# Mixture-of-experts block: VectorE turns the blocks in squares of 32 x 32, and each expert matrix is one transfer of 2 MB in runs of 16 KB

## The chip, the cores and the metric

The kernel runs on 1 core of one Trainium2 chip. The metric is the device time in microseconds (us), from the start of the program to its end, as the median of several runs. Besides the plain runs there is one profiled execution, whose trace all the rows below come from.

## The reference, cut to what matters

The reference is one decoder block on 1024 tokens of width 1024, all in float32: a pooling branch and a convolution branch over a shared projection, an output projection with a layer norm, a mixture of 32 experts of which each token uses two, a second norm, a gated per-layer embedding and a third norm. The change touches only the experts:

```python
def grouped_expert_ffn(hf, expert, weights, w_gate, w_up, w_down):
    ...
    def block_ffn(args):
        xblk, e = args
        return (jax.nn.silu(xblk @ w_gate[e]) * (xblk @ w_up[e])) @ w_down[e]

    yb = lax.map(block_ffn, (xb, block_expert)).reshape(P, D)
    y = jax.ops.segment_sum(yb * buf_w[:, None].astype(yb.dtype), buf_tok, num_segments=T + 1)
    return y[:T]
```

w_gate and w_up are 1024 x 512 for each expert and w_down is 512 x 1024, so each of the three matrices has 2 MiB, and the 32 experts have 201 MB. They are all read once from the chip's memory.

## The kernel before

**Stages.** The program has three stretches. Until about 330 us the two branches and the output projection run. From about 362 us to 883 us the experts run. After that the outputs of the experts are gathered, and the last norms and the embedding gate run.

**Blocks.** The kernel sorts the 2048 assignments (1024 tokens, 2 experts each) by expert and cuts each expert's rows into blocks of 32 tokens (BT = 32). The routing of these inputs, computed from the reference, gives 79 blocks. In the order in which the kernel takes the experts (v = 0 to 31) they have 1, 2, 1, 2, 1, 6, 1, 2, 2, 2, 4, 2, 2, 6, 1, 3, 1, 3, 2, 2, 2, 7, 2, 3, 1, 4, 1, 2, 1, 4, 3, 3 blocks. The last three experts have 4, 3 and 3.

**One block.** GpSimd gathers 128 pieces of 1 KB (32 tokens, four quarters of their row) by an indirect DMA into hblk, copies them to hcur (`block_in`, L743 to L751), and issues the next gather. In hcur partition 32 j + m holds quarter j of token m. TensorE turns hcur with two transposes against the identity (`h_block`, L1589), VectorE copies the result from PSUM to hTb (L1299). `gate_up` (L1596) then runs 32 matmuls, which the trace shows as 64 records: 8 chunks of the contraction by 4 column groups of 32. ScalarE takes the silu of the gate half (L941), VectorE multiplies by the up half (L1304, gact), TensorE turns the product (`turn_product`, L1612), and ScalarE copies it to aT (L945). `down` (L1617) runs 16 matmuls, shown as 32 records. ScalarE copies the output to yb[b] (`act_y`, L949) and issues four DMAs of 32 KB to y_dram (`store_y`, L957). There are two buffers yb, so the copy of one block waits until the stores of the block two before it have landed (L954).

**Order on TensorE.** A block's down matmuls run one block late: gate_up(n), two transposes of the next tokens, down of block n-1, transpose of the product of block n, gate_up(n+1). The experts are written out one after the other, each with a branch around a loop for its second and later blocks (L1642).

**Weights.** There are four slots for an expert's weights (SLOTS = 4; gu_w for gate and up, wd_w for down). SyncE issues the transfers. `piece` (L469) moves half a matrix, 1 MiB, as 4 KB runs: for gate and up a run is two rows of 512 columns, for down it is one row of 1024 columns. The first four experts are loaded by hand around the end of the projection, the last four pieces of these after the tables are ready (L514 to L520). Then `next_expert` (L522) issues six pieces for each of the other 28 experts. Before each it waits until the piece three before it has landed (IN_FLIGHT = 3), before the first it waits for the gate_up of the expert four before (gu_done), and before the down pieces for that expert's down (down_done). After the last piece SyncE loads the weights of the embedding gate, one transfer after the other (L551 to L556), and GpSimd turns the first four chunks of these into the high parts (L763 to L765) before it gathers the outputs of the experts (`gather_y`, L726, at L769).

**Queues.** The weights and everything else that SyncE issues use DMA queue q1, ScalarE's stores of y use q10, GpSimd's gathers use q0, and the fetching of instructions uses q8. All of them run on the core's 16 DMA engines.

Of the kernel before, what the change touches and what calls it, by code (L numbers as in the profile page):

```python
# [8 lines left out]
def build_block(nc, x, p, w_in, w_pool_mix, pool_scale, w_dw, b_dw, conv_ln_g, conv_ln_b, w_out,  # L9
# [48 lines left out]
    with ctx:  # L58
# [116 lines left out]
        hTb = scratch("hTb", [P, KQ, NQ, BT])  # L175
        sg = scratch("sg", [P, FQ])
        gact = scratch("gact", [P, FQ])
        aT = scratch("aT", [P, NQ, BT])
# [159 lines left out]
        hbt_done = sem("hbt_done")  # L338
# [4 lines left out]
        at_done = sem("at_done")  # L343
# [83 lines left out]
        def _(sp):  # L427
# [37 lines left out]
            wg_v = w_gate[0].rearrange("(g e) (h j q c) f -> e g h q j (c f)", g=NG, h=2, j=2, q=P)  # L465
            wu_v = w_up[0].rearrange("(g e) (h j q c) f -> e g h q j (c f)", g=NG, h=2, j=2, q=P)
            wd_v = w_down[0].rearrange("(g e) (h j q) d -> e g h q j d", g=NG, h=2, q=P)

            def piece(v, s, m, turn=0):  # L469

                e, g = NG_TURN * turn + v // NG, v % NG
                if m < 4:
                    dst = gu_w[s][:, m % 2, m // 2 * KH:(m // 2 + 1) * KH, :].rearrange("q (j c) f -> q j (c f)", j=2)
                    src = (wg_v, wu_v)[m % 2][bass.ds(e, 1), g, m // 2, :, :, :]
                else:
                    dst = wd_w[s][:, (m - 4) * KF // 2:(m - 3) * KF // 2, :]
                    src = wd_v[bass.ds(e, 1), g, m - 4, :, :, :]
                sp.dma_start(dst, src.rearrange("a q j n -> (a q) j n")).then_inc(part_in[s][m], 16)
# [36 lines left out]
            sp.wait_ge(hbt_done, 1)  # L515
# [5 lines left out]

            def next_expert(v, turn):  # L522
# [3 lines left out]
                for m in range(6):  # L526
# [5 lines left out]
                    if m >= IN_FLIGHT:  # L532
                        sp.wait_ge(part_in[s][m - IN_FLIGHT], 16 * (r + 1))
                    elif s:
                        sp.wait_ge(part_in[s - 1][m + 6 - IN_FLIGHT], 16 * (r + 1))
                    else:
                        sp.wait_ge(part_in[SLOTS - 1][m + 6 - IN_FLIGHT], 16 * r)
                    piece(v, s, m, turn)
# [64 lines left out]
        def _(pool):  # L603
# [139 lines left out]
            def block_in(n, b, i, first=False):  # L743

                pool.wait_ge(gath[b], 16 * (i + 1))
                if not first:
                    pool.wait_ge(hbt_done, n)
# [43 lines left out]
        def _(act):  # L791
# [151 lines left out]
            def act_at(n):  # L943
                act.wait_ge(at_done, n + 1)
                nc.scalar.activation(aT[:, :, :].rearrange("q j m -> q (j m)"), bank(2)[:, 0:P], CP).then_inc(at_ready, 1)  # L945

# [10 lines left out]
            def store_y(n, b):  # L957
                act.wait_ge(y_ready, n)
# [771 lines left out]
```

## Time and profile before

| | us |
|---|---|
| median of 3 runs | 1055.26 |
| lowest and highest | 1055.13, 1056.27 |
| the profiled execution, its own time | 1050.56 |
| its span, first to last instruction | 1048.5 |
| first gate_up of the experts starts | 361.87 |
| last down of the experts starts | 880.89 |
| busy: TensorE matmul / VectorE / ScalarE / GpSimd | 973.3 / 429.5 / 270.0 / 318.7 |
| moved by DMA | 275.40 MB, mean 263 GB/s |
| mean granted TensorE clock | 0.973 of full speed |

The profiled execution took 1050.56 us, 0.4% less than the median. 2.1 us of it lie outside the span. The page cuts the span in 40 slices of 26.2 us, in which a digit 9 means busy for 90% or more. The expert stretch is slices 15 to 34.

### The profile page before, as it was taken

The numbers are of one execution on the slowest core, as the hardware profiler recorded it, in microseconds if no ns is written. First come the engines' busy times: TensorE is split into PE (matmuls) and PEld (weight loads), VectorE is DVE, ScalarE is ACT, GpSimd is POOL, SyncE is SP. The second block draws the span as 40 slices with busy tenths as digits, with TensorE's granted clock in tenths as the row PEclk, the third lists the DMA queues.
The fourth block names the chain that finished last, engine by engine and source line by source line (L and its number), as shares of the span: only waits on it lengthen the run. The fifth ranks groups of instructions, "written<-read, shape, count | busy, mean of one in ns | idle before, by whom it ended". The sixth has DMA issues, their size and how long they took to land.

```text
span 1048.5 us, 25155 instructions
## 1 busy us (share of the span) xinstructions
PE 973.3 (93%) x9877; PEld 641.6 (61%) x9877; DVE 429.5 (41%) x703; ACT 270.0 (26%) x481; POOL 318.7 (30%) x374
## 2 busy tenths in 40 slices
PE   5999999799998779999999989999988999899996
PEld 4887777378886445555555545555545555487774
DVE  4299999954544400101001000001000003899864
ACT  4246354521111010111111111111111112465652
POOL 3096594800000221222222212222212224323531
PEclk7999999899997999999999999999999999999998
DMA  8211500662039599999999999999999997823111
GB/s 239 81 41 41 181 1 20 234 236 92 40 138 408 225 383 401 404 405 406 406 404 403 406 404 400 402 405 403 407 407 387 409 351 253 306 79 130 66 53 48
DMA packets 96829, 275.40 MB, mean 263 GB/s; under 512 B 11500, under 2 KB 35112, under 8 KB 96688
## 3 DMA queue, kind: packets, MB, share of 16 engines
q1 hardware_dynamic: 74768, 246.43, 60.3%
q0 software_dynamic: 6624, 17.29, 5.0%
q10 hardware_dynamic: 15360, 10.51, 3.1%
q8 instruction: 66, 1.08, 0.4%
q14 instruction: 11, 0.09, 0.0%
HBM read 257.66 MB, written 23.07 MB: 268 GB/s over the span
## 4 chain that ended last, share of the span: by engine, by line
PE 45%; DMA 32%; DVE 17%; issue 4%; ACT 1%; POOL 1%; SPq 0%; ACTq 0%; POOLq 0%; DVEq 0%
DMA wd_w<-in_w_down_dram 14%; PE ps L1605 12%; DMA gu_w<-in_w_gate_dram 10%; PE ps L380 7%; PE ps L382 7%; PE ps L381 7%; PE ps L1624 6%; DVE ps L1108 6%; DMA gu_w<-in_w_up_dram 3%; DMA wcs<-in_w_in_dram 2%; DMA xh<-h_dram 1%; PE ps L1593 1%; DVE xh L1361 1%; PE ps L1543 1%; DVE yt L1363 1%
## 5 line engine op out<-in xcount | busy, mean ns | idle before, releaser
L1605 PE MATMUL ps<-gu_w,hTb 128*32 128x256 f32 x5056 | 297.7, 386 | 22.4 <-issue 20.7
L1605 PEld LDWEIGHTS ps<-gu_w,hTb 128*32 128x32 f32 x5056 | 170.9, 111 | 122.9 <-issue 34.1
L1304 DVE TENSOR_TENSOR gact<-sg,ps 128x128 f32<-128x128 f32 x79 | 22.7, 287 | 467.6 <-ACT sg L941 467.6
L1624 PE MATMUL ps<-wd_w,aT 128*32 128x256 f32 x2528 | 152.9, 382 | 0.0
L716 POOL COPY gidx<-gtab 128x1 int32 (+1 forms) x82 | 15.1, 184 | 357.8 <-PE ps L1593 318.6
L1108 DVE SCALAR_TENSOR_TENSOR ps<-uT,prm,ps 128x512 f32<-128x512 f32 x184 | 122.3, 747 | 0.0
L721 POOL DMA_INDIRECT hblk<-h_dram,gidx x82 | 84.0, 1024 | 71.3 <-POOL hcur L749 68.7
L1624 PEld LDWEIGHTS ps<-wd_w,aT 128*32 128x32 f32 x2528 | 74.7, 109 | 50.3 <-ACT aT L945 0.8
L941 ACT ACTIVATE sg<-ps 128x128 f32<-128x128 f32 x81 | 22.4, 277 | 290.4 <-PE ps L1605 286.4
L380 PE MATMUL ps<-xTh,wch 128*128 128x512 f32 x192 | 78.0, 406 | 2.5 <-DVE wcl L1046 2.5
L381 PE MATMUL ps<-xTl,wch 128*128 128x512 f32 x192 | 75.4, 392 | 0.0
L382 PE MATMUL ps<-xTh,wcl 128*128 128x512 f32 x192 | 75.3, 392 | 0.0
L955 ACT ACTIVATE yb<-ps 128x256 f32<-128x256 f32 x80 | 30.6, 383 | 162.1 <-PE ps L1624 159.0
L1405 PE MATMUL ps<-ident 128*128 128x512 f32 x126 | 60.3, 633 | 1.5 <-POOL ident L613 1.5
L380 PE MATMUL ps<-wgh,yTh 128*128 128x512 f32 x128 | 51.2, 400 | 3.7 <-ACT sg L990 3.7
L380 PE MATMUL ps<-woh,mh 128*128 128x512 f32 x128 | 52.2, 407 | 0.0
L382 PE MATMUL ps<-woh,ml 128*128 128x512 f32 x128 | 50.6, 395 | 0.0
L381 PE MATMUL ps<-wol,mh 128*128 128x512 f32 x128 | 50.6, 395 | 0.0
L381 PE MATMUL ps<-wgl,yTh 128*128 128x512 f32 x128 | 50.1, 392 | 0.0
L689 POOL TENSOR_TENSOR acc<-acc,prod 128x1024 f32<-128x1024 f32 x20 | 47.8, 2392 | 7.2 <-ACT prod L857 5.5
L382 PE MATMUL ps<-wgh,yTl 128*128 128x512 f32 x128 | 50.0, 390 | 0.0
L1593 PEld LDWEIGHTS ps<-ident,hcur 128*128 128x128 f32 x160 | 25.1, 206 | 35.2 <-issue 32.5
(225 smaller groups left out, 1278.0 us busy)
## 6 DMA issues: line engine op xcount, KB each, us to landing
wd_w<-in_w_down_dram SPq DMA_DIRECT2D x64, 1024.0 KB
gu_w<-in_w_gate_dram SPq DMA_DIRECT2D x64, 1024.0 KB, 8.4
gu_w<-in_w_up_dram SPq DMA_DIRECT2D x64, 1024.0 KB, 8.8
y_dram<-yb ACTq DMA_DIRECT2D x320, 32.0 KB
wcs<-in_w_in_dram SPq DMA_DIRECT2D x12, 512.0 KB, 4.3
xh<-in_x_dram SPq DMA_DIRECT2D x4, 1024.0 KB, 9.9
wor<-in_w_out_dram SPq DMA_DIRECT2D x4, 1024.0 KB, 8.1
xh<-in_x_dram SPq DMA_DIRECT2D x2, 2048.0 KB, 8.4
```

The lines of the kernel that those rows point to most:

```text
L380: nc.tensor.matmul(dst, ah, bh, start=first, stop=False)
L381: nc.tensor.matmul(dst, ah, bl, start=False, stop=False)
L382: return nc.tensor.matmul(dst, al, bh, start=False, stop=last)
L689: nc.gpsimd.tensor_tensor(acc2[:, :], acc2[:, :], prod[n % 3][:, :], ADD).then_inc(prod_used, 1)
L721: nc.gpsimd.indirect_dma_start(out=hblk[b][:, :], out_offset=None, in_=h_dram, in_offset=bass.IndirectOffsetOnAxis(ap=gidx[b][:, 0:1], axi ...
L955: nc.scalar.activation(yb[b][:, :], bank(3)[:, 0:DQ], CP).then_inc(y_ready, 1)
L1108: V.scalar_tensor_tensor(acc, src, prm[:, i, j:j + 1], acc, MUL, ADD).then_inc(conv_step[th], 1)
L1304: V.tensor_tensor(gact[:, :], sg[:, :], bank(0)[:, FQ:2 * FQ], MUL).then_inc(gact_ready, 1)
L1405: ins = T.matmul(bank(b), ident[:, :], ident[:, :].unsqueeze(1).broadcast_to([P, 4, P]), start=True, stop=True)
L1593: ins = T.transpose(bank(1)[:, c * P:(c + 1) * P], hcur[:, :].rearrange("t (q c) -> t c q", c=KQ)[:, c, :], ident[:, :])
L1605: ins = T.matmul(ps[j * BT:(j + 1) * BT, 0, 0:2 * FQ].rearrange("q (a n) -> q a n", a=2), hTb[:, k % KQ, k // KQ, :], gu_w[s][:, :, k, j * ...
L1624: ins = T.matmul(ps[j * BT:(j + 1) * BT, 3, 0:DQ], aT[:, k, :], wd_w[s][:, k, j * DQ:(j + 1) * DQ], start=(k == 0), stop=(k == KF - 1))
```

## The change

- VectorE turns both operands of the matmuls, without TensorE and without PSUM: `transpose` works on squares of 32 x 32 inside groups of 32 partitions. Both the copies by which VectorE and ScalarE emptied PSUM (L1299, L945) and the three TensorE transposes of a block are gone.
- Such squares leave the contraction in another order: partition q of hTb holds rows 8 q to 8 q + 7 of the width of 1024, and partition q of aT holds rows 4 q to 4 q + 3 of the 512. The weights are therefore laid out in their own row order, `(q c)`: partition q takes eight consecutive rows of gate and up (16 KB) and four consecutive rows of down (16 KB).
- From the fifth expert on a new function `whole` moves a matrix as one transfer of 2 MiB in 16 KB runs. Two transfers are in flight. The first four experts keep halves of 1 MiB, now in runs of 8 KB.
- TensorE's waits change: gate_up waits for gact_ready (PSUM bank 0 has been read), and down waits for y_ready (bank 3 has been copied). Gate_up of the fifth expert and later waits for both whole matrices before its first matmul. VectorE waits for down_done of the block before it writes aT.
- GpSimd's next copy to hcur waits for VectorE's transpose (hbt_ready) instead of TensorE's.

```diff
+            wg_v = w_gate[0].rearrange("(g e) (q h c) f -> e g h q (c f)", g=NG, h=2, q=P)
...
+            wd_v = w_down[0].rearrange("(g e) (q h c) d -> e g h q (c d)", g=NG, h=2, q=P)
...
+            def whole(v, s, m, turn):
+
+                e, g = NG_TURN * turn + v // NG, v % NG
+                if m < 4:
+                    dst = gu_w[s][:, m, :, :].rearrange("q c f -> q (c f)")
+                else:
+                    dst = wd_w[s][:, :, :].rearrange("q c d -> q (c d)")
+                src = {0: wgw_v, 1: wuw_v, 4: wdw_v}[m][bass.ds(e, 1), g, :, :]
+                sp.dma_start(dst, src.rearrange("a q n -> (a q) n")).then_inc(part_in[s][m], 16)
...
-                for m in range(6):
+                for m, before in ((0, 1), (1, 4), (4, 0)):
                     if m == 0:
                         sp.wait_ge(gu_done, sp_end)
                     if m == 4:
                         sp.wait_ge(down_done, sp_end)
 
-                    if m >= IN_FLIGHT:
-                        sp.wait_ge(part_in[s][m - IN_FLIGHT], 16 * (r + 1))
+                    if m == 4:
+                        sp.wait_ge(part_in[s][before], 16 * (r + 1))
                     elif s:
-                        sp.wait_ge(part_in[s - 1][m + 6 - IN_FLIGHT], 16 * (r + 1))
+                        sp.wait_ge(part_in[s - 1][before], 16 * (r + 1))
...
-                    piece(v, s, m, turn)
+                    whole(v, s, m, turn)
...
-            def act_at(n):
-                act.wait_ge(at_done, n + 1)
-                nc.scalar.activation(aT[:, :, :].rearrange("q j m -> q (j m)"), bank(2)[:, 0:P], CP).then_inc(at_ready, 1)
...
             def h_block(n):
-                dve.wait_ge(hbt_done, n)
-                V.tensor_copy(hTb[:, :, :, :].rearrange("q c j m -> q (c j m)"), bank(1)[:, 0:DQ]).then_inc(hbt_ready, 1)
+                dve.wait_ge(hc_ready, n)
+                V.transpose(hTb[:, :, :], hcur[:, :].rearrange("q (i k) -> q k i", k=KC)).then_inc(hbt_ready, 1)
...
+            def turn_product(n):
+
+                dve.wait_ge(gact_ready, n + 1)
+                V.transpose(aT[:, :, :], gact[:, :].rearrange("q (i k) -> q k i", k=KF)).then_inc(at_ready, 1)
...
+            with dve.Fori(1, dve_blocks) as n:
+                dve.wait_ge(gu_done, n + 1)
                 h_block(n + 2)
+                dve.wait_ge(at_ready, n)
+                product(n)
+                dve.wait_ge(down_done, n)
+                turn_product(n)
...
-            def h_block(n):
-
-                pe.wait_ge(hc_ready, n)
-                for c in range(KQ):
-                    ins = T.transpose(bank(1)[:, c * P:(c + 1) * P], hcur[:, :].rearrange("t (q c) -> t c q", c=KQ)[:, c, :], ident[:, :])
-                ins.then_inc(hbt_done, 1)
-
             def gate_up(n, s, r):
 
                 pe.wait_ge(hbt_ready, n + 1)
...
-                            pe.wait_ge(part_in[s][m + 2 * (k // KH)], 16 * (r + 1))
+                            if r == 0 or k == 0:
+                                pe.wait_ge(part_in[s][m + 2 * (k // KH)], 16 * (r + 1))
+                    if k == 0 and not isinstance(n, int):
+                        pe.wait_ge(gact_ready, n)
...
-                                       hTb[:, k % KQ, k // KQ, :],
+                                       hTb[:, k, :],
...
                 pe.wait_ge(at_ready, n)
+                pe.wait_ge(y_ready, n)
```

The order of instructions moves at three places. The first is TensorE in the loop over an expert's second and later blocks (gu_w_50 and wd_w_52 to wd_w_53 are slots of the ring). Before:

```order
L1605 MATMUL ps<-gu_w_50,hTb 32x256 [waits part_in1_1,part_in1_0,hbt_ready]
L1605 MATMUL ps<-gu_w_50,hTb 32x256 x15
L1605 MATMUL ps<-gu_w_50,hTb 32x256 [waits part_in1_3,part_in1_2]
L1605 MATMUL ps<-gu_w_50,hTb 32x256 x15
L1591 REGISTER_ALU
L1593 MATMUL ps<-ident,hcur 128x128 [waits hc_ready]
L1593 MATMUL ps<-ident,hcur 128x128
L1624 MATMUL ps<-wd_w_52,aT 32x256 [waits part_in0_4,at_ready]
```

And after:

```order
L1624 MATMUL ps<-gu_w_50,hTb 32x256 [waits part_in1_1,gact_ready,part_in1_0,hbt_ready]
L1624 MATMUL ps<-gu_w_50,hTb 32x256 x31
L1638 MATMUL ps<-wd_w_53,aT 32x256 [waits part_in1_4,y_ready,at_ready]
L1638 MATMUL ps<-wd_w_53,aT 32x256 x15
L1653 REGISTER_ALU
```

The transposes have left TensorE's row, gate_up waits once and for more, and down waits for y_ready as well.

The second place is VectorE's loop over the blocks. Before:

```order
L1304 TENSOR_TENSOR gact<-sg,ps 128x128 [waits silu_ready]
L1298 REGISTER_ALU
L1299 COPY hTb<-ps 128x256 [waits hbt_done]
L1302 REGISTER_ALU
L1302 COMPARE_AND_BRANCH
```

And after:

```order
L1305 REGISTER_ALU [waits gu_done]
L1306 STREAM_TRANSPOSE hTb<-hcur 128x256 [waits hc_ready]
L1310 TENSOR_TENSOR gact<-sg,ps 128x128 [waits silu_ready,at_ready]
L1315 STREAM_TRANSPOSE aT<-gact 128x128 [waits gact_ready,down_done]
L1322 REGISTER_ALU
L1322 COMPARE_AND_BRANCH
```

VectorE turns the next tokens ahead of the product instead of copying them behind it, and gets a third instruction that waits for the down matmuls.

The third place is SyncE's queue for one expert of the ring. Before:

```order
L478 DMA gu_w_50<-in_w_gate_dram 128x2x1024
L478 DMA gu_w_50<-in_w_up_dram 128x2x1024 [waits part_in0_4]
L478 ISA [waits part_in0_5]
L478 DMA gu_w_50<-in_w_gate_dram 128x2x1024
L478 DMA gu_w_50<-in_w_up_dram 128x2x1024 [waits part_in1_0]
L478 DMA wd_w_53<-in_w_down_dram 128x2x1024 [waits part_in1_1,down_done]
L478 DMA wd_w_53<-in_w_down_dram 128x2x1024 [waits part_in1_2]
```

And after:

```order
L532 ISA [waits part_in0_1,gu_done]
L532 DMA gu_w_50<-in_w_gate_dram 128x4096
L532 DMA gu_w_50<-in_w_up_dram 128x4096 [waits part_in0_4]
L532 DMA wd_w_53<-in_w_down_dram 128x4096 [waits part_in1_0,down_done]
```

Six issues of two short runs for each partition have become three of one long run, and each waits for the transfer two before it.

## Rows read from the trace of the kernel before

**Rows 1.** The page: DMA's busy share and what it moved, in 40 slices.

```profile
DMA  8211500662039599999999999999999997823111
GB/s 239 81 41 41 181 1 20 234 236 92 40 138 408 225 383 401 404 405 406 406 404 403 406 404 400 402 405 403 407 407 387 409 351 253 306 79 130 66 53 48
```

**Rows 2.** SyncE's own waits over the whole span: line, what it waited for, total, times, longest.

```profile
SPq L478 <- DMA wd_w<-in_w_down_dram: 132.7, 55, 4.0
...
SPq L478 <- PE ps L1624: 0.4, 1, 0.4
```

**Rows 3.** Timeline of SyncE, 361 to 876 us: start, length, line, what, count.

```profile
382.86 2.93 SPq L478 DMA_DIRECT2D wd_w<-in_w_down_dram  x2
...
819.59 0.37 SPq L478 DMA_DIRECT2D gu_w<-in_w_gate_dram  x1
...
847.36 3.44 SPq L478 DMA_DIRECT2D wd_w<-in_w_down_dram  x2
851.57 22.25 SPq L555 DMA_DIRECT2D wgr<-in_w_ple_gate_dram  x4
```

**Rows 4.** Timeline of TensorE, 385 to 883 us: one block, two idle times, the end.

```profile
393.61 5.35 PE L1605 MATMUL ps<-gu_w,hTb 128*32 128x256 f32 x64 [3.89 <-issue]
...
603.31 1.93 PE L1624 MATMUL ps<-wd_w,aT 128*32 128x256 f32 x32
605.18 0.33 PE L1614 MATMUL ps<-ident,gact 128*128 128x128 f32 x1
605.44 3.66 PE L1605 MATMUL ps<-gu_w,hTb 128*32 128x256 f32 x64
609.03 0.50 PE L1593 MATMUL ps<-ident,hcur 128*128 128x128 f32 x2
609.46 1.93 PE L1624 MATMUL ps<-wd_w,aT 128*32 128x256 f32 x32
...
818.36 3.66 PE L1605 MATMUL ps<-gu_w,hTb 128*32 128x256 f32 x64 [1.10 <-issue]
...
873.88 3.66 PE L1605 MATMUL ps<-gu_w,hTb 128*32 128x256 f32 x64
```

**Rows 5.** Timeline of the end of the experts, 876 to 889 us, all engines.

```profile
881.30 2.02 POOL L765 CAST wph<-wpr 128x1024 fp32r<-128x1024 f32 x2 [6.59 <-DMA wpr<-in_w_ple_proj_dram]
...
882.75 6.70 PE L1405 MATMUL ps<-ident 128*128 128x512 f32 x15
...
883.26 4.01 POOL L765 CAST wgh<-wgr 128x1024 fp32r<-128x1024 f32 x2
```

**Rows 6.** Chain that ended last, 871 to 905 us: start, length, what.

```profile
885.48 2.43 DMA y_dram<-yb
```

**Rows 7.** Timeline, 603 to 604 us: VectorE behind one gate_up.

```profile
603.32 0.29 DVE L1304 TENSOR_TENSOR gact<-sg,ps 128x128 f32<-128x128 f32 x1 [5.54 <-ACT sg L941]
603.53 0.42 DVE L1299 COPY hTb<-ps 128x256 f32<-128x256 f32 x1
```

**Rows 8.** DMA view, 420 to 850 us: queue, packets, MB, share; issues, size.

```profile
q1 hardware_dynamic: 40778, 157.20, 91.3%
q10 hardware_dynamic: 12709, 8.69, 6.3%
...
y_dram<-yb ACTq DMA_DIRECT2D x265, 32.0 KB
```

**Rows 9.** DMA view, 60 to 100 us: w_in chunks in 512 B runs.

```profile
q1 hardware_dynamic: 4160, 2.10, 18.0%
```

**Rows 10.** DMA view, 108 to 124 us: one w_in chunk and a copy of x to y_dram.

```profile
DMA packets 1121, 4.74 MB, mean 296 GB/s; under 512 B 32, under 2 KB 1056, under 8 KB 1056
...
q1 hardware_dynamic: 1120, 4.72, 82.7%
```

**Rows 11.** Stretches: us, busy of each engine (x instructions), granted clock, DMA share, GB/s.

```profile
393.60:396.60 3.00, 2.99 (x32) 1.99 (x36) 0.00 (x0) 0.00 (x0) 0.00 (x0) 0.53 1.04 397
```

**Rows 12.** DMA view, 640 to 642.5 us: a time when y is being stored.

```profile
q1 hardware_dynamic: 218, 0.84, 83.4%
q10 hardware_dynamic: 184, 0.13, 15.4%
```

## What I predicted, and from what

> **What bounds the kernel now.** I read the page first. Its DMA line stands at 9 and its GB/s line at about 404 from slice 16 to slice 30 [rows 1], and in the table above TensorE is busy for 973.3 us of 1048.5. So two resources are nearly full in the expert stretch and the page alone doesn't decide between them. SyncE's own waits do: it waits 132.7 us for down pieces to land, 55 times, and only once, for 0.4 us, for TensorE to free a slot [rows 2]. The stream of weights is thus never held back by the compute. Its pace comes from SyncE's timeline: the first down piece of the fifth expert goes out at 382.86 and that of the last at 847.36, 27 experts in 464.5 us or 17.20 us for each [rows 3].
>
> Next I asked how far TensorE is from that pace. In the timeline one block is gate_up 605.44 to 609.03 (3.59), two transposes to 609.46 (0.43), a down of 1.87 and one transpose of 0.26, together 6.15 us [rows 4]. There are 79 blocks for 32 experts, 2.47 each, so TensorE needs 15.2 us for an expert on average and the DMA 17.2. But the experts are uneven, and the last three have 10 blocks. Gate and up of the first of these three have landed at 819.6 (SyncE then issues the next piece [rows 3]); their gate_ups begin at 818.36 and run on without an idle time to the end at 882.75 [rows 4, 5]. So the end of the experts is the stream up to about 820 us, and then TensorE for ten blocks.
>
> A second path ends at almost the same time. When the last weights are issued, SyncE loads the weights of the embedding gate, four times 1 MB and wpr, one behind the other (from 851.57, for 22 us) [rows 3]. wpr lands at 881.30, and GpSimd casts for 2.02 and 4.01 us, to 887.27 [rows 5]. The last y lands at 885.48 + 2.43 = 887.91 [rows 6]. Only then does GpSimd gather the outputs. The two paths are 0.6 us apart. That decides what the compute part of the change can bring by itself.
>
> **The change, part by part.**
>
> TensorE loses 0.43 + 0.26 us in each block, so a block costs 3.59 + 1.87 = 5.46 us. What takes the transposes' place is on VectorE. No row shows a transpose there. The nearest rows are its copy of the same 128 x 256 numbers out of PSUM, 0.42 us, and the product over 128 columns, 0.29 us [rows 7]. I take these two values, and three times as much (1.3 and 0.9 us) as the upper bound; the lower one is nothing. Cover: the next gate_up needs hTb and gact 1.87 us (the down matmuls) after the end of gate_up. hTb would be there after 0.15 + 0.42, and gact, which is now queued behind that transpose, after about 0.15 + 0.42 + 0.29 + 0.1 = 0.96 us. At the upper bound it is 0.15 + 1.3 + 0.29 + 0.1 = 1.84, just hidden. aT is turned after the down matmuls, and the 3.59 us of the next gate_up hide it at either bound. Behind the wait for down_done nothing is queued on VectorE but the next round, which needs a gate_up that has just begun. GpSimd's copy to hcur waits for VectorE's turn at 0.6 us instead of the 0.43 of TensorE; it is needed 5 us later. The new waits for gact_ready and y_ready were implied before by the order on TensorE and ScalarE, and cost nothing.
>
> On the path these 0.69 us count ten times, in the last ten blocks: 6.9 us. If nothing else changed, the second path (GpSimd's casts, 887.27) would be late next, and only 0.6 us would be left of them.
>
> The stream is what moves both paths. I price a DMA packet from two rows. From 420 to 850 us the queue q1 had 40778 packets, 157.20 MB, for 91.3% of 16 engines [rows 8]: 0.913 x 16 x 430 us / 40778 = 154.0 ns for a mean of 3855 B. From 60 to 100 us it had 4160 packets of 505 B for 18.0% [rows 9]: 27.7 ns. The line through both has 0.0377 ns for a byte and 8.7 ns for a packet. An expert's 6.29 MB are 1536 packets of 4 KB and become 384 of 16 KB. 1152 packets fewer x 8.7 ns / 16 engines = 0.63 us for an expert, 17.20 to 16.57. For 28 experts: 17.6 us. The first four experts' 8 KB runs fall before or at the start of the stream; 512 packets fewer there are 0.3 us, which I leave out.
>
> Bounds of this term. Nothing, if the packets wait for the memory and not for their own start. Below nothing: the only long packets in the trace are 64 of 64 KB in the copy of x to y_dram. They took 0.827 x 256 us less the 1056 short ones at 27.7 ns = 182 us, or 2.85 us each [rows 10]. By that a 16 KB run costs 712 ns, against 8.7 + 618 = 626 by the line and 653 for four of today's, so an expert would take 24 x (712 - 653) ns = 1.4 us more, 40 us in all. I take the line, as the copy also writes to the chip's memory and the weights don't. The row of the stream itself is the nearest one.
>
> The Trainium skill, "DMA: Bandwidth & Descriptors", section Bandwidth, has single loads of 1 MB at 341 GB/s and of 16 MB at 425 GB/s. By that, an estimate, the stream would go from 404 to 425 GB/s, 0.85 us less for an expert or 24 us in all, where the rows give 17.6. Here 1 MB pieces already reach 404 [rows 1], since three are in flight.
>
> In flight there are two transfers of 2 MB for three of 1 MB. When one lands, 2 MB are still queued either way, 5 us of work, and the issue takes 0.4 us. No gap, cost nothing; if the cover were gone it would be the latency of a load, about 2 us at each of 84 transfers. Gate_up now waits for both whole matrices where it could start on the first halves. Only where TensorE waits for the stream does that cost: once on the path, before the last three experts, 1.2 us (818.36 against 819.6).
>
> Sum for TensorE's path: both matrices of the third last expert land at 819.6 - 26 x 0.63 = 803.2. TensorE is idle for several us before, and such an idle time has a price: after 3.89 us of it one gate_up took 5.35 instead of 3.66 us [rows 4], with a granted clock of 0.53 in its first 3 us [rows 11], which is the level of 1.2 GHz. That is 1.7 us. Then 9 x 5.46 = 49.1 to the start of the last gate_up, and from there 882.75 - 873.88 = 8.87 less 0.69, 8.2 us. End at 862.2, y landed 5.2 later, 867.4. Sum for the second path: 887.27 - 17.6 = 869.7. The second is the later one, so GpSimd gathers 887.91 - 869.7 = 18.2 us earlier. Everything behind is untouched and moves with it. Against the profiled execution's own time: 1050.56 - 18.2 = 1032.4, with a span of 1030. The median of the runs lies 4.7 us above the profiled one, so I forecast 1055.26 - 18.2 = **1037 us**.
>
> **The rivals.**
>
> *The stores of y queue behind long runs.* An engine of the DMA serves its queues in turn. In 2.5 us of storing, 184 packets of y stood beside 218 of weights [rows 12], about one for one. A block has four stores, so 265 are 66 blocks, and 12709 / 66 = 192 packets a block, 12 for each engine [rows 8]. If each has to let one 16 KB packet pass, it costs 12 x (0.626 + 0.034) = 7.9 us for a block, where today it is 12 x 0.19 = 2.3. ScalarE may copy a block only when the stores of the block two before have landed, and down now waits for the copy. The point from which this decides is 16.57 / 2.47 = 6.7 us for a block. Worst case: while the stream runs, 16.57 / 7.9 = 2.1 blocks pass for each expert, the other 0.37 take 2.0 us in which the stream stands still because the slots are full, 18.6 us for an expert or 39 more than now: 1094. Best case: a y packet waits for at most one weight packet, there are only 24 of these for an expert against 29.6 of y, and each pause of the stream empties both buffers, so nothing is lost: 1037. For: the near equality of 184 and 218. Against: the counts don't show that every y packet waits. If a quarter go right behind another one, a block costs 9 x 0.626 + 0.4 = 6.0 us, less than 6.7. Between its ends I put its middle at 1058, nearer to the better one, since the pauses come once an expert. This is the rival that ends slower than before.
>
> *A whole share in one turn.* If an engine finished its share of a transfer before it changed queue, the wait would be 8 x 0.626 = 5.0 us, four times a block, 20 us for each block and over 1000 us in all. Today's shares of 16 packets would then cost 4 x 2.6 = 10.4 us a block, more than the 6.15 that blocks take, and the counts show the two queues mixed [rows 12]. So it gets 1 in 100. The Trainium skill, "DMA: Bandwidth & Descriptors", section on queues, rings and completion order, has each engine drain a packet of some 9 to 17 descriptors before it switches; by it this rival would hold, and the trace speaks against it.
>
> *The stream doesn't gain.* Then the second path keeps its place: 1055.26 - 0.6 = 1055, no change, although TensorE saves 79 x 0.69 = 54 us of busy time.
>
> *Long runs are slower,* as the 64 KB row has it: 1055 + 40 = 1095.
>
> **How the numbers follow.** Forecast as summed: 0.56, with a range of its own of 1035 (TensorE's path limits at 887.91 - 867.4 = 20.5) to 1043 (6 ns for a packet). The y queue holds back: 0.24, of which 0.08 still end faster, 0.05 the same and 0.11 slower. No gain of the stream: 0.10, the same. Long runs slower: 0.07. The rest, a whole share in one turn, a clock that stays low, a VectorE transpose far above its bound: 0.03, slower. A measurement of this kernel can tell 0.2%, 2 us, from no change. Faster 0.64, same 0.15, slower 0.21. The range from 1033 to 1068 leaves out the 64 KB case, the upper part of the y case, and the rest, somewhat under 2 in 10.
>
> **What would show it.** Right: q1 with under 13,000 packets in the same stretch, pace of SyncE's down issues 16.6 us, wgr first issued near 834, GpSimd's first gather near 870.5, TensorE with several idle times of 3 to 10 us that end with a DMA of gu_w. TensorE's block 5.46 us wherever it doesn't wait. Wrong: ScalarE's copy of yb waiting for the DMA of y_dram in the middle of the stretch, or SyncE waiting for gu_done, would be the y queue. A pace of 17.2 or more with DMA at 9 would be the stream without gain. A gate_up waiting for VectorE would be a transpose above 1.3 us.

## The result, and the profile after

| | before | after |
|---|---|---|
| median, us | 1055.2 (4 runs) | 1067.25 (4 runs) |
| lowest and highest | 1047.23, 1056.27 | 1065.56, 1069.48 |
| span of the profiled execution | 1048.5 | 1067.6 |

The change made the kernel slower, by 12 us: the ratio is 1.0136, with a 95% interval of 1.0096 to 1.0175. The forecast was 1037 us. The time lies inside the range, on the side to which I had given 0.21.

The page of the changed kernel, DMA's share and GB/s in 40 slices (compare [rows 1]):

```profile
DMA  8211501551049599999999699996999975733111
GB/s 237 78 40 41 177 1 50 226 226 70 39 180 413 223 397 423 424 421 411 418 423 402 270 416 407 420 423 244 409 419 422 419 281 187 264 125 128 65 44 55
```

Two things stand in these rows. Undisturbed slices of the expert stretch move 402 to 424 GB/s, most of them over 415, where before they moved 400 to 407: the long runs do what they should. But the slices with 270 and 244 have no counterpart before. Something stops the stream. The waits between 420 and 860 us say what (engine, line, what it waited for, total, times, longest):

```profile
DVE hTb L1306 <- PE ps L1624: 246.4, 64, 11.0
ACT yb L963 <- DMA y_dram<-yb: 211.8, 53, 6.5
...
PE ps L1624 <- DVE gact L1310: 49.1, 43, 2.2
```

SyncE's own waits in the same stretch:

```profile
SPq L532 <- PE ps L1624: 28.8, 3, 15.1
```

ScalarE waits 53 times for the stores of y, and this stretch has some 62 blocks. In the kernel before there was no such row. SyncE waited 0.4 us for TensorE there [rows 2] and now 28.8 us: 12.6, 15.1 and 1.1. ScalarE's timeline shows the rhythm in between (start, length, queue or engine, line, what, idle before it and its releaser):

```profile
500.43 0.38 ACT L963 ACTIVATE yb<-ps 128x256 f32<-128x256 f32 x1 [4.71 <-DMA y_dram<-yb]
500.97 1.82 ACTq L968 DMA_DIRECT2D y_dram<-yb  x4
...
507.12 0.38 ACT L963 ACTIVATE yb<-ps 128x256 f32<-128x256 f32 x1 [3.67 <-DMA y_dram<-yb]
...
594.25 0.38 ACT L963 ACTIVATE yb<-ps 128x256 f32<-128x256 f32 x1 [4.02 <-DMA y_dram<-yb]
```

Fourteen copies stand from 500.43 to 594.25, each released by a landed store: 93.8 / 13 = 7.2 us for a block, whatever TensorE could do. They are the last of a row of 24 such copies that begins at 426.40. SyncE's timeline at the end of this row of blocks:

```profile
577.90 0.33 SPq L532 DMA_DIRECT2D gu_w<-in_w_up_dram  x1
583.43 0.33 SPq L532 DMA_DIRECT2D wd_w<-in_w_down_dram  x1
601.33 0.33 SPq L532 DMA_DIRECT2D gu_w<-in_w_gate_dram  x1
```

Issues normally follow each other after 5.5 us; the last one here comes after 17.9. All four slots are full and the stream stands. With nothing to compete with, the stores land at once, and ScalarE's next copy, at 596.84, waits for nothing. This is the first of the two holes; the second has an issue at 726.30 and the next at 746.66. The queues from 420 to 850 us (packets, MB, share of 16 engines):

```profile
q1 hardware_dynamic: 10674, 155.49, 86.1%
q10 hardware_dynamic: 11791, 8.06, 5.9%
```

q1 has 10674 packets for 40778 before, each 0.861 x 16 x 430 us / 10674 = 555 ns.

The stream is not all that is late. GpSimd gathers the outputs of the experts only when the last y has landed, with its casts long done:

```profile
854.33 0.33 SPq L532 DMA_DIRECT2D wd_w<-in_w_down_dram  x1
...
911.39 1.03 POOL L742 DMA_INDIRECT yp<-y_dram,ypos  x1 [7.32 <-DMA y_dram<-yb]
```

When the last down matrix is issued at 854.33, 12 copies to yb are still to come, and 57 us pass until the gather; in the kernel before it was 41 (847.36 to 888.84).

### The profile page after: what moved, and what is told of

It reads as the page before. It is cut to its first block, busy times and chain, and to the rows that moved or that the text cites. A ratio compares the mean times of both kernels' runs of the same rounds, so it can differ in the third digit from the quotient of the medians.

```text
span 1067.6 us, 24543 instructions
## 1 busy us (share of the span) xinstructions
PE 922.0 (86%) x9634; PEld 646.5 (61%) x9634; DVE 481.8 (45%) x782; ACT 256.1 (24%) x401; POOL 316.0 (30%) x374
## 3 DMA queue, kind: packets, MB, share of 16 engines
q1 hardware_dynamic: 38096, 246.43, 57.1%
## 4 chain that ended last, share of the span: by engine, by line
PE 39%; DMA 31%; DVE 17%; issue 5%; ACTq 4%; ACT 2%; POOL 0%; SPq 0%; POOLq 0%; DVEq 0%
DMA y_dram<-yb 30%; PE ps L1624 9%; PE ps L378 7%; PE ps L380 7%; PE ps L379 7%; DVE ps L1114 6%; ACTq L968 4%; PE ps L1638 4%; DMA wcs<-in_w_in_dram 2%; PE ps L1566 1%; ACT yb L963 1%; DVE xh L1384 1%; DVE yt L1386 1%; DVE diag L1083 1%; PE ps L1428 1%
## 5 line engine op out<-in xcount | busy, mean ns | idle before, releaser
L1624 PE MATMUL ps<-gu_w,hTb 128*32 128x256 f32 x5056 | 304.2, 391 | 79.1 <-DVE gact L1310 51.2
L1624 PEld LDWEIGHTS ps<-gu_w,hTb 128*32 128x32 f32 x5056 | 192.4, 113 | 186.2 <-issue 113.9
L1306 DVE STREAM_TRANSPOSE hTb<-hcur 128x256 f32<-128x256 f32 x80 | 52.1, 651 | 310.4 <-PE ps L1624 305.5
L1638 PE MATMUL ps<-wd_w,aT 128*32 128x256 f32 x2528 | 155.2, 381 | 19.9 <-issue 19.5
L1638 PEld LDWEIGHTS ps<-wd_w,aT 128*32 128x32 f32 x2528 | 93.2, 110 | 73.4 <-issue 38.6
```

Of the source, the lines that this page charges most:

```text
L1306: V.transpose(hTb[:, :, :], hcur[:, :].rearrange("q (i k) -> q k i", k=KC)).then_inc(hbt_ready, 1)
L1624: ins = T.matmul(ps[j * BT:(j + 1) * BT, 0, 0:2 * FQ].rearrange("q (a n) -> q a n", a=2), hTb[:, k, :], gu_w[s][:, :, k, j * FQ:(j + 1) * FQ],
L1638: ins = T.matmul(ps[j * BT:(j + 1) * BT, 3, 0:DQ], aT[:, k, :], wd_w[s][:, k, j * DQ:(j + 1) * DQ], start=(k == 0), stop=(k == KF - 1))
```

## The experiments

Each run was timed beside the kernel before on the same chip, and its ratio is to that kernel. The first four ask about run length and the y queue.

**r8k_1mb.** `piece` and the six transfers for an expert stay, so weights move in halves of 1 MB and 8 KB runs.

```diff
-                for m, before in ((0, 1), (1, 4), (4, 0)):
+                for m in range(6):
...
-                    whole(v, s, m, turn)
+                    piece(v, s, m, turn)
```

> The changed kernel, but every weight transfer is half a matrix (1 MB) in runs of 8 KB and three are in flight, as SyncE did before; VectorE's turns stay. Theory (each packet of y lets one weight packet pass): a turn costs 0.31 us in place of 0.61, a block's stores 12 x 0.35 = 4.2 us, less than the 5.2 to 5.5 us of a block, so ScalarE's wait for the DMA of y_dram falls from 212 us to under 20 us and the time to 1040 to 1048. Rival (the loss comes from VectorE's turns or from TensorE's new waits): nothing of that is changed, so 1060 or more with the same idle times.

Measured: 1043.03 us, ratio 0.9903 (0.9871 to 0.9936), faster than both kernels. There is no wait for y_dram; ScalarE waits for TensorE, as it should. From 500 to 800 us:

```profile
q1 hardware_dynamic: 15345, 111.73, 90.1%
```

That is 282 ns for a mean of 7281 B; the line of the prediction gives 8.7 + 274.5 = 283. The pace is (841.78 - 384.60) / 27 = 16.93 us for an expert.

**r4k_1mb.** The same with 4 KB runs, 8 KB apart in the matrix.

```diff
+            wg4 = w_gate[0].rearrange("(g e) (q j h c) f -> e g h q j (c f)", g=NG, h=2, j=2, q=P)
...
+                    src = (wg4, wu4)[m % 2][bass.ds(e, 1), g, m // 2, :, :, :]
```

> As r8k_1mb, but in runs of 4 KB in the ring (each 1 MB transfer takes every second 4 KB of a partition's 16 KB). This is the computing half of the change with the packets of before. Theory of the y queue: no wait for y_dram, pace of the stream 17.2 us for an expert as before, TensorE faster but the second path (loads of the gate's weights, GpSimd's casts) keeps the end: 1053 to 1056. If 8 KB runs bring the stream nothing, this is as fast as r8k_1mb. Rival (VectorE's turns): 1060 or more.

Measured: 1065.01 us, ratio 1.0114 (1.0075 to 1.0154), 9 us above the range I had given, where the rival of VectorE's turns stood. The y queue didn't bind here: there is no wait for y_dram. The pace was (862.44 - 387.97) / 27 = 17.57 us. vec_only below shows that the turns on VectorE are not the cause.

**y_half and y_quarter.** The changed kernel with two of the four stores of a block, and with one, so that half and three quarters of the experts' output are left out.

```diff
-                for j in range(NQ):
+                for j in range(2):
```

> As y_quarter, but two of the four stores are made (half of the experts' output is missing). Theory of the y queue: 6 packets per engine and block, 6 x 0.64 = 3.9 us, still under a block's 5.2 us: almost no wait for y_dram, 3 to 10 us above y_quarter. If the wait were one of latency that any store has, it would fall in proportion to the bytes: about half of the 212 us would be left, and the time near 1055.

> The changed kernel with 16 KB runs, but only the first of the four stores of each block is made, so three quarters of the experts' output are never written (y_dram is filled with copies of x early, and the result is not the reference's). Theory of the y queue: 3 packets of y per engine and block in place of 12, 2 us, no wait for y_dram left; the time comes to the forecast of 1037, or some us less, since y's own bytes are gone too (6% of the DMA's time, up to 20 us). Rival (VectorE, TensorE's waits): above 1055.

Measured: y_half 1026.96 us, ratio 0.9737 (0.9693 to 0.9781); y_quarter 1021.12 us, 0.9679 (0.9639 to 0.972). In y_half, with half of the packets of y, the wait for them is not half of 211.8 us but nearly nothing:

```profile
ACT yb L964 <- DMA y_dram<-yb: 1.5, 1, 1.5
```

So y's stores decide from a point on, and that point is passed somewhere between 6 and 12 packets for an engine and block.

The next four take the parts apart.

**vec_only.** VectorE's turns alone; `piece` and its views of the weights are those of before, so that the weights' rows don't belong to the rows of hTb.

```diff
-            wg_v = w_gate[0].rearrange("(g e) (q h c) f -> e g h q (c f)", g=NG, h=2, q=P)
+            wg_v = w_gate[0].rearrange("(g e) (h j q c) f -> e g h q j (c f)", g=NG, h=2, j=2, q=P)
```

> One part alone: VectorE turns the blocks as in the changed kernel, but the weights move word for word as in the kernel before (pieces of 1 MB in 4 KB runs, each piece one gapless stretch of the chip's memory, three in flight). The rows of the weights then don't belong to the rows of hTb, so the output isn't the reference's; the work is the same. Theory: the turns on VectorE cost nothing and bring nothing while the stream sets the pace, and what made r4k_1mb 10 us slower is its source: 4 KB read, 4 KB left out. Then the pace is 17.2 us for an expert, as before, the loads of the embedding gate and GpSimd's casts end last as before, and the time is 1052 to 1057 us. Rival: the turns themselves slow the stream or the blocks (VectorE reads hcur while GpSimd and the DMA write near it; TensorE idles more and gets a lower clock). Then the time is that of r4k_1mb, 1062 to 1068 us, with a pace of 17.5.

Measured: 1052.65 us, ratio 0.999 (0.9962 to 1.0019), pace (852.62 - 387.32) / 27 = 17.23. The turns bring nothing by themselves and cost nothing; this held. From 420 to 850 us gate_up never waits for gact there. r4k_1mb differs in its source and in one more thing, that gate_up waits for all four pieces; which of them cost its 0.34 us for an expert was not told apart.

**r16k_1mb.** 16 KB runs, but 1 MB in a transfer: 64 partitions each.

```diff
+                    dst = gu_w[s][h * (P // 2):(h + 1) * (P // 2), m % 2, :, :].rearrange("q c f -> q (c f)")
```

> The changed kernel with 1 MB transfers again, three in flight, but still in 16 KB runs: a piece is 64 of the 128 partitions. It takes the length of a run and the size of a transfer apart. Theory: the length of the run decides, since a packet of y lets one packet of weights pass. Then ScalarE waits for the stores of y as in the changed kernel (about 200 us between 420 and 860 us) and the time is 1060 to 1072 us. Rival: the 2 MB in one transfer, or two in flight instead of three, is what holds the stores back. Then ScalarE hardly waits for y and the time is near that of r8k_1mb, 1040 to 1048 us.

Measured: 1452.25 us, ratio 1.3764 (1.3698 to 1.3829). It answers another question than the one put. The DMA view from 500 to 800 us:

```profile
DMA packets 10418, 66.76 MB, mean 223 GB/s; under 512 B 2944, under 2 KB 6047, under 8 KB 6699
...
q1 hardware_dynamic: 4631, 60.67, 91.1%
q10 hardware_dynamic: 4652, 3.18, 5.9%
```

The engines are as busy as ever and move half: 944 ns for a mean packet of 13.1 KB, where the line gives 503. Transfers that write 64 neighbouring partitions run at half the rate here. The Trainium skill, "SBUF — State Buffer", section "Door 1: The DMA port swizzle", has partitions 0 to 63 behind eight of the sixteen ports, and 64 to 127 behind the other eight; the 223 GB/s beside some 420 agree.

The run still says something on the y queue. The two queues moved 4652 and 4631 packets, one for one, and a turn was dearer. A packet of y takes 61 ns here, so 12 turns are 12 x (0.944 + 0.061) = 12.1 us. The 24 copies to yb from 512.84 to 796.92, each released by a landed store, are 12.35 us apart.

**y_one.** One store of 128 KB for a block in place of four.

```diff
-                for j in range(NQ):
-                    act.dma_start(y_blocks[bass.ds(n - 1, 1), j, :, :].rearrange("a m n -> (a m) n"),
-                                  yb[b][j * BT:(j + 1) * BT, :]).then_inc(y_stored[b], 16)
+                act.dma_start(y_blocks[bass.ds(n - 1, 1), :, :, :].rearrange("a j m n -> (a j) m n"),
+                              yb[b][:, :]).then_inc(y_stored[b], 16)
```

> The changed kernel with one store of 128 KB for a block of y in place of four of 32 KB. The same bytes in the same 128 packets of 1 KB, but one packet of bookkeeping for an engine instead of four: 9 packets for an engine and block instead of 12. Theory: the stores take turns with 16 KB packets, so a block needs 9 x 0.59 = 5.3 us instead of 12 x 0.59 = 7.1; the point from which it decides was worked out as 16.6 / 2.47 = 6.7 us. Then ScalarE's wait for y falls from 212 us to under 40 us and the time to 1025 to 1040 us. Rival: not the number of turns but the bytes of y, or the writing to the chip's memory beside long reads, is slow. Then nothing changes, 1062 to 1070 us.

Measured: 1199.71 us, ratio 1.141 (1.1352 to 1.1468), far off both expectations. Its DMA view from 500 to 800 us, and ScalarE's timeline:

```profile
q10 hardware_dynamic: 4323, 4.29, 4.3%
...
y_dram<-yb ACTq DMA_DIRECT2D x33, 128.0 KB
```

```profile
511.93 0.38 ACT L963 ACTIVATE yb<-ps 128x256 f32<-128x256 f32 x1 [10.92 <-DMA y_dram<-yb]
...
531.76 0.38 ACT L963 ACTIVATE yb<-ps 128x256 f32<-128x256 f32 x1 [18.07 <-DMA y_dram<-yb]
```

4323 / 33 = 131 packets a store: 128 of data and only about 4 of bookkeeping, one for each engine that takes part. So four engines carried 33 packets each. 33 x 0.59 = 19.5 us, and the two copies stand 19.8 us apart. That holds while the stream runs. In between it stands (SyncE waits 180 us for TensorE from 420 to 860 us) and stores land sooner, so that a block takes 300 / 33 = 9.1 us on average. My edit was bad, and the price of the turns is what it shows. The Trainium skill, "DMA: Bandwidth & Descriptors", section "Why a DMA increments its semaphore by 16 and not by 1", lets the largest number up to 16 that divides the slowest dimension on both sides choose the engines; here these are 4 and 128, so 4, and the trace agrees.

**r8k_plefree.** r8k_1mb with the loads of the embedding gate issued at once.

```diff
-                if c:
-
-                    sp.wait_ge(ple_in, 16 * c)
```

> r8k_1mb (8 KB runs, 1 MB pieces) without the wait that lets each load of the embedding gate start only when the one before has landed. Its trace has those loads from 845.6 to 875.7 us, then 6 us of casts on GpSimd, and the gather of the outputs at 881.8, while the last down of the experts begins at 866 us. Theory: the loads are the last to end. All at once they need 6 MB at 0.41 MB/us = 15 us, the casts end near 868 and the last y lands near 873, so the gather comes about 8 us sooner: 1034 to 1038 us. Rival: the loads at full rate hold back the last stores of y and gathers of tokens, so that TensorE's path ends later by as much: 1040 to 1045 us.

Measured: 1034.77 us, ratio 0.9827 (0.9782 to 0.9872); the theory held. GpSimd's timeline of r8k_1mb:

```profile
875.69 2.02 POOL L763 CAST wph<-wpr 128x1024 fp32r<-128x1024 f32 x2 [13.78 <-DMA wpr<-in_w_ple_proj_dram]
```

and that of r8k_plefree:

```profile
869.62 2.02 POOL L760 CAST wph<-wpr 128x1024 fp32r<-128x1024 f32 x2 [4.81 <-DMA wpr<-in_w_ple_proj_dram]
```

The casts begin 6.1 us earlier, although TensorE's last down is 2.9 us later in this execution (869.02 for 866.13).

**vec_only_plefree and before_plefree.** The same three lines taken out of vec_only and of the kernel before.

> vec_only (VectorE turns, weights moved word for word as before, so the output isn't the reference's) without the wait that lets each load of the embedding gate start only when the one before has landed. It tests the step that TensorE's shorter blocks are worth 6.9 us in the last ten blocks but are hidden by the second path, the loads of the embedding gate and GpSimd's casts. vec_only took 1052.65 us; in its trace TensorE's last down begins at 871 and GpSimd's casts end near 892. Theory: with that path out of the way the gain shows, 1043 to 1047 us. Rival: the second path doesn't bind, or its loads at full rate slow TensorE's path as much: 1050 to 1055 us.

> The kernel before, only without the wait that lets each load of the embedding gate start when the one before has landed. It is the control for vec_only_plefree (1043.66 us, ratio 0.9918). Theory, as the prediction read the end of the experts: TensorE's path and the loads and casts end within 0.6 us of each other, so freeing the loads alone brings at most 1 us: 1050 to 1054 us against 1052.5, and the 9 us of vec_only_plefree need both the shorter blocks and the free loads. Rival: the loads alone were late, by more than the profiled execution shows, and the shorter blocks bring nothing: 1043 to 1047 us.

Measured: vec_only_plefree 1043.66 us, ratio 0.9918 (0.9888 to 0.9947); before_plefree 1052.91 us, 0.9998 (0.997 to 1.0026). Free loads alone bring nothing, short blocks alone bring nothing (vec_only), both together 9.0 us by the medians of vec_only and vec_only_plefree (7.6 by their ratios). That is what two paths that end together look like. In before_plefree the casts end at 881.6, and GpSimd then waits for the last y:

```profile
890.82 1.03 POOL L727 DMA_INDIRECT yp<-y_dram,ypos  x1 [9.25 <-DMA y_dram<-yb]
```


**mix_d16 and mix_g16.** r8k_plefree with 16 KB runs for down alone, and for gate and up alone.

```diff
+            ORDER = [(0, piece), (1, piece), (2, piece), (3, piece), (4, whole)]
+            LAG = 3
```

> r8k_plefree with the down matrix alone as one transfer of 2 MB in 16 KB runs; gate and up stay halves of 1 MB in 8 KB runs. It asks how much of the long run can be had below the point where the stores of y bind. Theory (a packet of y lets one packet of weights pass): the mean weight packet is (512 x 0.30 + 128 x 0.56) / 640 = 0.35 us, a block of y 12 x 0.38 = 4.6 us, under the 6.7 us that a block has, so ScalarE hardly waits for y. The stream has 128 packets fewer for an expert, 128 x 8.7 ns / 16 = 0.07 us, 2 us in 28 experts: 1031 to 1035 us against 1034.8. Rival: a block that is stored wholly during the 5 us of a down matrix waits as in the changed kernel, and this loses more than is gained: 1036 to 1045 us.

> r8k_plefree with gate and up as whole matrices in 16 KB runs and down as halves in 8 KB runs, the reverse of mix_d16. Theory: the mean weight packet is (256 x 0.30 + 256 x 0.56) / 512 = 0.43 us, a block of y 12 x 0.46 = 5.5 us on average, still under 6.7, but 7.1 us in the stretches of gate and up, two thirds of the time. Where an expert has many blocks in a row ScalarE waits, in all 20 to 80 us where the changed kernel has 212. The stream gains 256 x 8.7 ns / 16 = 0.14 us for an expert, 4 us in all: 1030 to 1038 us. Rival: what counts is not the mean but whether any long run stands in the queue; then it is slow like the changed kernel, 1055 us or more.

Measured: mix_d16 1032.44 us, ratio 0.982 (0.9779 to 0.9861), the fastest kernel here that computes the reference; mix_g16 1035.1 us, 0.9833 (0.9798 to 0.9867). Between these two and r8k_plefree the intervals overlap. ScalarE's wait from 420 to 830 us in mix_g16:

```profile
ACT yb L964 <- DMA y_dram<-yb: 129.2, 43, 5.9
```

That is more than the 20 to 80 us I expected, and it costs nothing that can be seen: SyncE waits 0.2 us for TensorE there. In mix_d16 the row has 21.9 us. A wait hurts only when it stops the stream or leaves TensorE a row of blocks at the end.

After r16k_1mb and y_one two things were still open, and two more runs settle them.

**y_nine.** One store for a block again, but to 128 rows of 1 KB without gaps.

```diff
+            y_whole = y_dram.rearrange("(b m) (j n) -> b (m j) n", m=BT, j=NQ)
...
+                act.dma_start(y_whole[bass.ds(n - 1, 1), :, :].rearrange("a q n -> (a q) n"),
+                              yb[b][:, :]).then_inc(y_stored[b], 16)
```

> What y_one meant to be. Its trace showed 132 packets for a store (128 and 4 of bookkeeping) where 144 were expected: the split follows the first dimension of four, so only 4 of the 16 engines carried it, 33 packets each. Here the 128 rows of 1 KB go to one gapless stretch of y_dram (the rows of a block stand there in another order, so the output isn't the reference's; bytes and packets are the same). Now all 16 engines should carry 8 rows and one packet of bookkeeping each, 144 packets a store. Theory (each packet of y lets one 16 KB packet pass): 9 x 0.59 = 5.3 us for a block, under the 6.7 us a block has, so ScalarE waits for y in few places, under 100 us in all, the stream is not stopped, and the time falls from 1067 to 1025 to 1038 us (y_half: 1027). Rival: the time for a store goes by bytes or by the store as a whole, not by turns; then it stays at 1060 us or more.

Measured: 1036.53 us, ratio 0.9813 (0.9779 to 0.9846). The DMA view from 500 to 800 us has 6916 / 48 = 144 packets a store, so 9 for each of 16 engines:

```profile
q10 hardware_dynamic: 6916, 6.30, 6.1%
...
y_dram<-yb ACTq DMA_DIRECT2D x48, 128.0 KB, 10.5
```

The runs of the weights are still 16 KB, the bytes of y the same, the transfers 2 MB. Three turns fewer for an engine and block, and 31 us of the changed kernel's time are gone (34 by the ratios). ScalarE still waits for y, above the 100 us I gave, mostly at 5.2 to 5.8 us for a block, and SyncE hardly waits for TensorE (420 to 860 us):

```profile
ACT yb L963 <- DMA y_dram<-yb: 123.8, 44, 4.2
...
SPq L532 <- PE ps L1637: 0.2, 1, 0.2
```

Two more things differ from the changed kernel: there is one issue for a block instead of four, and the rows of y land without gaps. Neither is the cause by itself, since r8k_1mb and r8k_2mb keep the four issues and the gaps and hardly wait for y.

**r8k_2mb.** The changed kernel's transfers, with each partition's 16 KB in two runs of 8 KB.

```diff
-            wgw_v = w_gate[0].rearrange("(g e) (q c) f -> e g q (c f)", g=NG, q=P)
+            wgw_v = w_gate[0].rearrange("(g e) (h q c) f -> e g q h (c f)", g=NG, h=2, q=P)
```

> The changed kernel, 2 MB in one transfer and two in flight as there, but each partition's 16 KB come as two runs of 8 KB from two places of the matrix (rows h, q, c instead of q, c; the rows then don't belong to those of hTb, so the output isn't the reference's). It is what r16k_1mb meant to tell, run length apart from transfer size. Theory: run length alone decides. A block of y needs 12 x 0.33 = 4.0 us, ScalarE waits under 20 us for y, and the time is that of r8k_1mb, 1040 to 1046 us. Rival: size or number of the transfers in flight matters as well: 1052 us or more, or a wait for y of over 100 us.

Measured: 1043.55 us, ratio 0.9886 (0.9854 to 0.9917), that of r8k_1mb. The wait for y from 420 to 860 us:

```profile
ACT yb L963 <- DMA y_dram<-yb: 3.3, 2, 1.7
```

Between 1 MB with three in flight and 2 MB with two the time is the same; the length of the run decides.

## Why the prediction was wrong, point by point

**What bounds the kernel before: right.** The stream, then TensorE for ten blocks, with the embedding gate's loads beside it. vec_only, vec_only_plefree and before_plefree show the two paths and that each hides the other.

**TensorE's block: right in kind, the saving too small.** I had 5.46 us for a block. Undisturbed it is 5.18, from this timeline of the changed kernel:

```profile
623.33 1.92 PE L1638 MATMUL ps<-wd_w,aT 128*32 128x256 f32 x32
625.06 3.65 PE L1624 MATMUL ps<-gu_w,hTb 128*32 128x256 f32 x64
628.51 1.71 PE L1638 MATMUL ps<-wd_w,aT 128*32 128x256 f32 x28
```

From down to down it is 628.51 - 623.33 = 5.18. I had read 3.59 and 1.87 from starts with a transpose behind each; without one, gate_up takes 3.45 and down 1.73. At a change of expert it is 5.7 to 5.8. In vec_only eight blocks of the end take 42.6 us (gate_ups from 828.19 to 870.78) and before they took 49.4 (824.51 to 873.88), so 0.85 us for a block or 8.5 for ten, where I had 6.9; vec_only_plefree found 9.0.

**VectorE's transposes: under-sized, inside the bound.** (Groups of the changed kernel by line: busy, mean ns.)

```profile
L1306 DVE STREAM_TRANSPOSE hTb<-hcur 128x256 f32<-128x256 f32 x80 | 52.1, 651 | 310.4 <-PE ps L1624 305.5 <-POOL hcur L761 4.9
L1315 DVE STREAM_TRANSPOSE aT<-gact 128x128 f32<-128x128 f32 x79 | 33.1, 419 | 30.8 <-PE ps L1638 26.1
```

0.65 and 0.42 us for the 0.42 and 0.29 that I took from copy and product. They stay under TensorE's work, as vec_only shows. The 49.1 us in which gate_up waits for gact are no price of theirs: gact stands behind ScalarE's silu, and this behind the copy that waits for y. vec_only and y_nine have the same transposes and no such row.

**The packet's price: right.** 555 ns for 14.6 KB against 558 by the line, 282 against 283 for 8 KB runs. The 64 KB row was no guide. Where nothing stops the stream, the pace of 16 KB runs is (839.15 - 387.44) / 27 = 16.73 us in y_nine, 0.16 above the sum.

**The step that failed** is the weight between the forecast and the rival of the y queue, and in it one assumption. I had the mechanism, its 12 packets for an engine and block, and the point of 6.7 us, and then let a quarter of the packets go free ("9 x 0.626 + 0.4 = 6.0 us, less than 6.7"). None of them go free in the rows here. A block takes 12 x (0.555 + 0.034) = 7.1 us by the packets' own durations, and 7.2 by ScalarE's timeline; in y_one a store on four engines takes 33 turns and 19.8 us. The counts of 218 and 184 [rows 12] pointed to it. In the changed kernel, in the row of blocks from 500 to 590 us, the two queues stand one for one:

```profile
q1 hardware_dynamic: 2359, 34.41, 90.9%
q10 hardware_dynamic: 2312, 1.58, 5.5%
```

With 7.1 above 6.7 (and 7.9 by the prediction's own packet of 626 ns) the profile before already spoke for this case, and it should have had most of the chance.

It also came out above its middle, 1067 for 1058, and the trace shows where. In the price of this rival I had counted pauses once an expert. Instead TensorE falls behind over a row of 24 blocks, the four slots fill, and the stream stands twice, 12.4 and 14.9 us beyond the usual 5.5. And I had left out of it the blocks that TensorE still has to do when the stream ends. In y_nine the gather stands at 878.52, 32.9 us earlier than the 911.39 of the changed kernel:

```profile
878.52 1.46 POOL L742 DMA_INDIRECT yp<-y_dram,ypos  x1 [1.66 <-DMA y_dram<-yb]
```

The ring begins 1.8 us later in y_nine (387.44 for 385.68), from its first to its last down issue it takes 16.9 us less (451.7 for 468.6), and from there to the gather 17.7 us less (39.4 for 57.1), with 8 copies left instead of 12. So about half of the loss is the two holes, less what the stream catches up behind them, and half is the row of blocks at the end.

**The forecast's number** is found again where the y queue is relieved: 1036.5 us in y_nine for 1037. That agreement is partly luck. The profiled executions of the two kernels differ by only 11 us (1037.2 against 1048.5 of span): the pace gives (17.20 - 16.73) x 27 = 12.7, the ring's first down load goes out at 387.44 instead of 382.86, 4.6 us later, and the rest, 2.1 us, comes after the last down issue (39.4 us to the gather for 41.5). Of the 4.6 us, 3.9 stand already at the last store to h_dram (328.39 for 324.50), ahead of the experts; r8k_1mb, with the same code there, has it at 325.52, so a part of it is scatter between executions.

**The rival by a whole share in one turn** is out: it wanted 20 us for a block and the trace has 7.2. The Trainium skill, "DMA: Bandwidth & Descriptors", section "Queues, rings and completion order", has an engine drain a packet of about 9 to 17 descriptors before it turns to another queue; the 7.2 us of 12 turns, the 12.35 of 12 dearer ones in r16k_1mb and the 19.8 of 33 agree with one descriptor for each turn and speak against more.

## What to carry to other kernels

A longer run makes a stream faster by its packets' fixed cost, an estimated 8.7 ns each here, and makes every small packet of another queue wait for a longer one; before lengthening a run, multiply the small stores' packets for each engine by the new packet's time and set it against the time that one round of the loop may take. Look at the end of the stretch too, where the blocks left over stand alone. A store can be made cheaper in turns instead of bytes, as y_nine shows with 9 for 12, but look at how many engines carry it. And where two paths end together, neither of two edits brings anything alone: try them as a pair before giving either up.

## What I had not expected of the hardware

- The queues of the weights and of y took turns packet for packet, whatever a packet's length: 2359 packets of weights stood beside 2312 of y. Beside weight packets of 0.56 us, 12 turns took 7.2 us and 33 took 19.8; beside packets of 0.94 us, 12 took 12.35.
- With transfers over 64 neighbouring partitions the core moved 223 GB/s and q1 kept the engines at 91%, where with 128 partitions it moved 400 to 427.
- The number of engines follows the shape of the address pattern: by the packets of bookkeeping it was 4 in y_one and 16 in y_nine, for 128 rows of 1 KB in both, and 163 us lay between them.
- 4 KB runs from every other 4 KB of the memory, with the later start of gate_up, took 17.57 us for an expert, and gapless ones 17.23; that was not told apart.
- VectorE's transpose took 651 ns for 256 columns of float32 and 419 for 128, more than its copy out of PSUM of the same size, 0.42 us [rows 7].
